# Combining a row's two maps one row ahead in differential attention, with mask and row extreme fused on VectorE

## The chip, the cores and the metric

The kernel runs on one core of a Trainium2 chip. The metric is the device time of one execution in microseconds (us); the kernel before takes 2557.42 us, the median of three runs (2555.79 to 2558.06). The engines are TensorE (PE, with its weight loads PEld), VectorE (DVE), ScalarE (ACT), GpSimd (POOL), and SyncE (SP), which issues most DMAs. Each engine works through its own list of instructions in order, and semaphores tie the lists together.

## The reference

A decoder trunk of two layers on 1024 tokens of width 1024. Layer 0 has four differential-attention heads and four forgetting-attention heads, layer 1 gated linear attention; each layer has a squared-ReLU MLP and an input gate. The change is in layer 0's attention:

```python
def diff_attention(q, k, v, lam):               # 4 heads, width 128, halves of 64
    scale = DIFF_HALF ** -0.5
    q1, q2 = q[..., :DIFF_HALF] * scale, q[..., DIFF_HALF:] * scale
    k1, k2 = k[..., :DIFF_HALF], k[..., DIFF_HALF:]
    def block(start):                           # 128 queries
        mask = kpos[None, :] <= qpos[:, None]
        s1 = jnp.einsum('bhqd,bhkd->bhqk', qb1, k1).astype(jnp.float32)
        s2 = jnp.einsum('bhqd,bhkd->bhqk', qb2, k2).astype(jnp.float32)
        a1 = jax.nn.softmax(jnp.where(mask, s1, -jnp.inf), axis=-1)
        a2 = jax.nn.softmax(jnp.where(mask, s2, -jnp.inf), axis=-1)
        w = (a1 - lam * a2).astype(v.dtype)
        return jnp.einsum('bhqk,bhkd->bhqd', w, v)

def forgetting_attention(q, k, v, log_f):       # 4 heads, width 128
    c = jnp.cumsum(log_f, axis=-1)
    def block(start):
        sc = jnp.einsum('bhqd,bhkd->bhqk', qb, k).astype(jnp.float32) * scale
        sc = sc + cb[..., :, None] - c[..., None, :]
        a = jax.nn.softmax(jnp.where(mask, sc, -jnp.inf), axis=-1)
        return jnp.einsum('bhqk,bhkd->bhqd', a.astype(v.dtype), v)
```

## The kernel before

All products run in split precision: an operand is kept as a rounded part (`_hi`, made by ACT) and a remainder (`_lo`, made by DVE), and a product is three matmuls (L771 to L773). Activations are stored transposed, 128 channels on the partitions, tokens in columns.

**Attention, head by head.** `attention(hd, diff, share, ...)` exists once per engine; the four differential heads come first, then the four forgetting heads. A head has 8 rows; row i is the 128 queries i*128 and on, with (i+1)*128 keys. In a differential head a row has two maps (mp 0 and 1), whose scores lie in the two halves of the PSUM tensor `s_ps`. The steps of a row, in a differential head:

- PE `scores(i, mp)`: two matmuls for each 512 keys (L859, L861), then one matmul of `ident_r` by `mask_r` (L867), which adds -1e30 above the diagonal in the last 128 columns. A forgetting head has one map, three product matmuls, one that subtracts the cumulative gate, and the same mask matmul. There are 4*8*2 + 4*8 = 96 mask matmuls.
- DVE `negmax(i, mp)` (L2115): the negated row maximum from `s_ps` into a column of `colc`.
- ACT `exps(i, mp)` (L1492): the exponential from `s_ps` to the buffer `prob`, with the row sum, which a second small instruction reads out.
- DVE `coefficients(i)`: reciprocals of the two sums (L2144), and the second times minus lambda (L2146).
- ACT multiplies map 0 by its coefficient (L1515, "scale" below); DVE combines the maps (L2167, `scalar_tensor_tensor`): this row of weights is announced by `w_ready`.
- PE `transposes(i)` (L883): 128x128 blocks into `to_ps[:, 0:512]`, one group of up to four blocks for rows 0 to 3, two groups for rows 4 to 7. ACT copies a group to `pt_hi` (L1533), DVE makes `pt_lo` from it (L2183) and announces it by `tr_lo`. All groups use the same PSUM bank, so PE waits at each group for the `tr_lo` of the group before.
- PE `values(c)`: for each two rows the product with the values; DVE copies the result out (L2120).

**What sets the order.** Between these steps PE does other work: `fill(point)` issues the projection of the next head in pieces of three matmuls (128x512, a piece below). How many pieces stand at which point is a table, `DIFF_SHARE`: 4 and 3 ahead of the rows, then four numbers for each row (after map 0's scores, after map 1's scores, between the transpose groups, after them): rows 4 to 6 have 1,2,3,1, then 1,1,3,1 and 1,1,2,1. DVE and ACT take the finished units of that projection at `take(point)`: DVE evacuates (L2054, L2057), ACT rounds the next weights (`whi`, L1406) and DVE makes their remainder (`wlo`, L2027). The last forgetting head has no next head; its filler is the output projection.

PE's program for row i is: scores(i+1, 0), fill, scores(i+1, 1), fill, values (even i from 2 on), transposes group 0, fill, transposes group 1, fill. In the iteration of row i, DVE does negmax(i+1, 0), combine of row i, negmax(i+1, 1), for i below 3 the coefficients of row i+1, the copy out of `values`, the `pt_lo` of row i, then for i from 3 on the coefficients of row i+1. ACT does scale of row i, exps(i+1, 0), for i below 3 exps(i+1, 1), the `pt_hi` of row i, and for i from 3 on exps(i+1, 1) behind them. Both maps of a row lie in `prob`, rows 0 to 3 in alternate halves of it (`row_place`).

Of the kernel before, what the change touches and what calls it, by code (L numbers as in the profile page):

```python
# [24 lines left out]
F32 = mybir.dt.float32  # L25
# [6 lines left out]
P = 128  # L32
# [30 lines left out]
MASKED = -1.0e30  # L63
# [241 lines left out]
def build_trunk(nc, x_t, p_t, panels, folds, gains, b_f, lam_vec, g_sub, w_gk, b_gk, g_on, out_t):  # L305
# [4 lines left out]
    with ctx:  # L310
# [58 lines left out]
        h, prob = m["h"], m["prob"]  # L369
        q_hi, q_lo, k_hi, k_lo, v_hi, v_lo = (m[n] for n in ("q_hi", "q_lo", "k_hi", "k_lo", "v_hi", "v_lo"))  # L370
# [14 lines left out]
        ident_r = sb("ident_r", [P, P], F32R)  # L385
        mask_f = zt[:, 0, 0:P]
# [3 lines left out]
        mask_r = sb("mask_r", [P, P], F32R)  # L390
        negones_r = sb("negones_r", [P, P], F32R)
# [6 lines left out]
        gl_r = sb("gl_r", [P, SEQ], F32R)  # L398
# [369 lines left out]
        def _(pe):  # L768
# [66 lines left out]
            def attention(hd, diff, share):  # L835
# [11 lines left out]
                def scores(i, mp):  # L847
                    keys = (i + 1) * P
                    bank_pair = mp if diff else i % 2
                    qs = slice(i * P, (i + 1) * P)  # L850
                    for c0 in range(0, keys, HALF):
                        c1 = min(keys, c0 + HALF)
                        out = s_ps[:, bank_pair, c0:c1]
                        if not diff and c0 and i >= 2 and GROUPS[i - 2] == 2:
                            pe.wait_ge(tr_lo, hd.times(GROUPS_HEAD).at(sum(GROUPS[:i - 1])))
                        if diff:

                            k_both = k_pair[mp][:, c0:c1]
                            nc.tensor.matmul(out, q_twice[mp][:, qs], k_both, start=True, stop=False,  # L859
                                             skip_group_check=True)  # L860
                            nc.tensor.matmul(out, q_rest[mp][:, qs], k_both, start=False, stop=False,  # L861
                                             skip_group_check=True)
                        else:
                            product(out, q_hi[:, qs], q_lo[:, qs], k_hi[:, c0:c1], k_lo[:, c0:c1], True, False)
                            nc.tensor.matmul(out, negones_r[:], cm[:, c0:c1], start=False,
                                             stop=False, skip_group_check=True)
                    nc.tensor.matmul(s_ps[:, bank_pair, i * P:keys], ident_r[:], mask_r[:], start=False,  # L867
                                     stop=True, skip_group_check=True).then_inc(scores_ready, 1)

                def transposes(i, done, between):  # L870
                    pe.wait_ge(w_ready, hd.times(NQT).at(i + 1))
                    for g in range(GROUPS[i]):
# [8 lines left out]
                        row = prob[:, 1, row_place(i, (i + 1) * P)] if diff else prob[:, i % 2]  # L881
# [60 lines left out]
            def gk_sums(hd, out=to_ps):  # L942

                pe.wait_ge(gk_w, hd.at(1))
                for half in range(2):
                    last = nc.tensor.matmul(out[:, half_cols(half)], wgk_h[:], gl_r[:, half_cols(half)],
                                            start=True, stop=True)
                last.then_inc(gk_sum, 1)
# [245 lines left out]
        def _(gp):  # L1194
# [17 lines left out]
            steps.link(nc.gpsimd.memset(mask_f, 0.0))  # L1212
            nc.gpsimd.affine_select(out=mask_f, in_=mask_f, compare_op=ALU.is_ge, fill=MASKED,
# [181 lines left out]
        def _(act):  # L1395
# [81 lines left out]
            def attention(hd, diff, share, following, next_diff):  # L1477
# [20 lines left out]
                A(v_hi[:].rearrange("p a n -> p (a n)"), to_ps[:], ACT.Copy).then_inc(v_hi_ready, 1)  # L1498
                if not diff:
# [5 lines left out]
                for i in range(NQT):  # L1505
# [4 lines left out]
                    if diff:  # L1510

                        n, c = (i + 1) * P, RL + 2 * (i % 2)
                        act.wait_ge(coef_ready, hd.times(2 * NQT).at(2 * i + 1))
                        row = prob[:, 0, row_place(i, n)]
                        A(row, row, ACT.Copy, scale=colc[:, c:c + 1]).then_inc(scaled_ready, 1)  # L1515
                    if ahead:
# [22 lines left out]
                    if 3 <= i < NQT - 1 and diff:  # L1539
                        exps(i + 1, 1)  # L1540
# [419 lines left out]
            A(ident_r[:], ident[:], ACT.Copy)  # L1960
            A(mask_r[:], mask_f, ACT.Copy)
            act.wait_ge(const_ready, 1)
            A(negones_r[:], ones[:], ACT.Copy, scale=-1.0).then_inc(ph_ready, 1)
# [50 lines left out]
        def _(dve):  # L2014
# [89 lines left out]
            def attention(hd, diff, share, following, next_diff):  # L2104
# [6 lines left out]
                def negmax(i, mp):  # L2111
# [3 lines left out]
                    V.tensor_reduce(colc[:, c:c + 1], s_ps[:, mp if diff else i % 2, 0:n], AX, ALU.max,  # L2115
                                    negate=True).then_inc(negmax_ready, 1)
# [31 lines left out]

                done = 0
                if diff:  # L2150
                    coefficients(0)
                else:
                    weights(0)
                for i in range(NQT):

                    n, c = (i + 1) * P, 2 * (i % 2)
# [6 lines left out]
                    if diff:  # L2163
                        dve.wait_ge(coef_ready, hd.times(2 * NQT).at(2 * i + 2))
                        dve.wait_ge(scaled_ready, hd.times(NQT).at(i + 1))
                        at = row_place(i, n)
                        V.scalar_tensor_tensor(prob[:, 1, at], prob[:, 1, at], colc[:, C2 + c + 1:C2 + c + 2],  # L2167
                                               prob[:, 0, at], ALU.mult, ALU.add).then_inc(w_ready, 1)
# [20 lines left out]
                    if diff and 3 <= i < NQT - 1:  # L2189
                        coefficients(i + 1)  # L2190
# [547 lines left out]
            V.memset(colc[:, QS:QS + DIFF_HEADS], 64 ** -0.5).then_inc(o_evacuated, 1)  # L2738
            V.memset(colc[:, QS + DIFF_HEADS:QS + HEADS], 128 ** -0.5)
# [62 lines left out]
            split_gates(Idx(DIFF_HEADS))  # L2802
            for hd in range(DIFF_HEADS):
# [16 lines left out]
            steps.link(V.tensor_copy(gl_r[:], gl_t[:]))  # L2820
            V.tensor_tensor(gl_r[P // 2:P], gl_t[P // 2:P], gl_r[P // 2:P], ALU.subtract)
# [139 lines left out]
```

## Time and profile before

| | |
|---|---|
| runs | 2557.42 us median (2555.79 to 2558.06) |
| profiled execution | 2556.47 us, span 2554.8 us |
| granted TensorE clock | 0.995 of 2.4 GHz, mean of the span |
| PE busy | 2507.0 us (98%) |
| DVE busy | 1860.1 us (73%) |
| ACT busy | 1155.7 us (45%) |
| differential heads | about 57 to 285 us, 57 us each |
| forgetting heads | about 285 to 501 us |

Busy time is the union of an engine's instructions. Consecutive matmuls overlap, so their pitch (start to start) is shorter than the duration shown. A time in brackets behind a row is how long the engine sat idle before it, and what ended that. "L867" is a line of the kernel before.

### The profile page before, as it was taken

The numbers are of one execution on the slowest core, as the hardware profiler recorded it, in microseconds if no ns is written. First come the engines' busy times: TensorE is split into PE (matmuls) and PEld (weight loads), VectorE is DVE, ScalarE is ACT, GpSimd is POOL, SyncE is SP. The second block draws the span as 40 slices with busy tenths as digits, with TensorE's granted clock in tenths as the row PEclk, the third lists the DMA queues.
The fourth block names the chain that finished last, engine by engine and source line by source line (L and its number), as shares of the span: only waits on it lengthen the run. The fifth ranks groups of instructions, "written<-read, shape, count | busy, mean of one in ns | idle before, by whom it ended". The sixth has DMA issues, their size and how long they took to land.

```text
span 2554.8 us, 32414 instructions
## 1 busy us (share of the span) xinstructions
PE 2507.0 (98%) x11924; PEld 2075.7 (81%) x11924; DVE 1860.1 (73%) x2578; ACT 1155.7 (45%) x1880; POOL 763.0 (30%) x566
## 2 busy tenths in 40 slices
PE   9999999899999999999999999999999999999998
PEld 7888888787888778887778888888788886888887
DVE  7777555657666789988675658675766669999866
ACT  6565433535444444444642334353534444444364
POOL 2000000033322266666420000002423225666542
PEclk9999999999999999999999999999999999999999
DMA  4001000123333433232231011113233343332222
GB/s 147 25 26 34 25 26 26 52 80 103 111 105 115 138 118 103 99 128 70 75 107 42 26 34 33 33 44 105 83 120 108 104 139 107 123 108 100 83 67 83
DMA packets 78689, 207.87 MB, mean 81 GB/s; under 512 B 8673, under 2 KB 10737, under 8 KB 78545
## 3 DMA queue, kind: packets, MB, share of 16 engines
q1 hardware_dynamic: 75552, 195.85, 23.0%
q0 software_dynamic: 2272, 7.77, 0.8%
q10 hardware_dynamic: 720, 2.36, 0.2%
q8 instruction: 87, 1.43, 0.2%
q14 instruction: 58, 0.47, 0.1%
HBM read 163.48 MB, written 42.47 MB: 81 GB/s over the span
## 4 chain that ended last, share of the span: by engine, by line
PE 81%; DVE 13%; ACT 3%; issue 2%; DMA 1%; POOL 1%; DVEq 0%; POOLq 0%; ACTq 0%; SPq 0%
PE gemm_ps L771 12%; PE gemm_ps L773 12%; PE gemm_ps L772 12%; PE s_ps L771 8%; PE s_ps L773 8%; PE s_ps L772 8%; PE to_ps L773 5%; PE to_ps L772 5%; PE to_ps L771 5%; PE s_ps L973 1%; DVE wlo L2450 1%; DVE b_blocks_lo L2547 1%; DVE a_blocks L2547 1%; PE to_ps L883 1%; DVE wlo L2027 1%
## 5 line engine op out<-in xcount | busy, mean ns | idle before, releaser
L771 PE MATMUL gemm_ps<-a_hi,whi 128*128 128x512 f32 x992 | 407.9, 411 | 6.1 <-DVE a_lo L2091 3.5
L773 PE MATMUL gemm_ps<-a_hi,wlo 128*128 128x512 f32 x992 | 388.2, 391 | 0.0
L772 PE MATMUL gemm_ps<-a_lo,whi 128*128 128x512 f32 x992 | 387.2, 390 | 0.0
L771 PEld LDWEIGHTS gemm_ps<-a_hi,whi 128*128 128x128 f32 x992 | 187.1, 189 | 41.6 <-DVE a_lo L2091 5.2
L773 PEld LDWEIGHTS gemm_ps<-a_hi,wlo 128*128 128x128 f32 x992 | 186.2, 188 | 41.2
L772 PEld LDWEIGHTS gemm_ps<-a_lo,whi 128*128 128x128 f32 x992 | 187.2, 189 | 31.4 <-issue 1.0
L2450 DVE TENSOR_TENSOR wlo<-wraw,whi 128x512 fp32r<-128x512 f32 (+1 forms) x204 | 181.9, 892 | 33.0 <-ACT whi L1676 32.5
L1676 ACT ACTIVATE whi<-wraw_a 128x512 fp32r<-128x512 f32 (+1 forms) x204 | 122.7, 602 | 179.6 <-PE s_ps L773 137.5
L2450 DVE TENSOR_TENSOR wlo<-wraw_a,whi 128x512 fp32r<-128x512 f32 (+1 forms) x204 | 176.0, 864 | 32.2 <-ACT whi L1676 31.1
L1304 POOL TENSOR_TENSOR hid_raw<-hid_raw 128x512 f32<-128x512 f32 x104 | 173.9, 1682 | 78.0 <-DVE a_blocks L2547 28.9
L771 PE MATMUL s_ps<-b_blocks_hi,whi 128*128 128x512 f32 x448 | 177.9, 397 | 8.5 <-DVE wlo L2450 8.3
L771 PE MATMUL s_ps<-a_blocks,whi 128*128 128x512 f32 x448 | 177.4, 396 | 6.0 <-issue 3.0
L772 PE MATMUL s_ps<-b_blocks_lo,whi 128*128 128x512 f32 x448 | 176.6, 394 | 0.0
L773 PE MATMUL s_ps<-b_blocks_hi,wlo 128*128 128x512 f32 x448 | 176.5, 394 | 0.0
L1228 POOL COPY sumsq<-zs 128x512 f32<-128x512 f32 x12 | 9.5, 802 | 558.1 <-ACT zs L1639 509.4
L773 PE MATMUL s_ps<-a_blocks,wlo 128*128 128x512 f32 x448 | 174.5, 389 | 0.0
L772 PE MATMUL s_ps<-a_blocks,whi 128*128 128x512 f32 x448 | 174.4, 389 | 0.0
L1676 ACT ACTIVATE whi<-wraw 128x512 fp32r<-128x512 f32 (+1 forms) x204 | 122.0, 598 | 92.7 <-PE to_ps L773 38.7
L2027 DVE TENSOR_TENSOR wlo<-wraw,whi 128x1024 fp32r<-128x1024 f32 x85 | 108.5, 1277 | 66.4 <-ACT whi L1406 65.8
L1231 POOL TENSOR_TENSOR sumsq<-sumsq,zs 128x512 f32<-128x512 f32 x76 | 103.0, 1382 | 152.8 <-ACT zs L1639 93.0
L1406 ACT ACTIVATE whi<-wraw 128x1024 fp32r<-128x1024 f32 x86 | 90.6, 1053 | 100.9 <-PE gemm_ps L773 80.4
L1289 POOL TENSOR_TENSOR wraw_a<-wraw_a 128x512 f32<-128x512 f32 (+1 forms) x68 | 97.9, 1440 | 112.7 <-DVE wlo L2450 112.7
(417 smaller groups left out, 6430.1 us busy)
## 6 DMA issues: line engine op xcount, KB each, us to landing
wraw<-panels SPq DMA_DIRECT2D x89, 512.0 KB, 3.6
wraw<-folds SPq DMA_DIRECT2D x60, 512.0 KB, 4.2
wraw_a<-folds SPq DMA_DIRECT2D x60, 512.0 KB, 4.3
hid_raw<-hidden SPq DMA_DIRECT2D x120, 256.0 KB, 3.7
hidden<-sumsq SPq DMA_DIRECT2D x64, 256.0 KB, 3.1
hidden<-zs SPq DMA_DIRECT2D x32, 256.0 KB, 2.1
hidden<-zt SPq DMA_DIRECT2D x32, 256.0 KB, 2.0
h<-x_t SPq DMA_DIRECT2D x12, 512.0 KB, 5.6
```

The costliest lines, as they stand in the source:

```text
L771: nc.tensor.matmul(out, hi_w, hi_x, start=start, stop=False, skip_group_check=True)
L772: nc.tensor.matmul(out, hi_w, lo_x, start=False, stop=False, skip_group_check=True)
L773: return nc.tensor.matmul(out, lo_w, hi_x, start=False, stop=stop, skip_group_check=True)
L883: last = nc.tensor.transpose(turned(i, g, diff)[:, (j - 4 * g) * P:(j - 4 * g + 1) * P], row[:, j * P:(j + 1) * P], ident[:])
L1231: nc.gpsimd.tensor_tensor(sumsq[:, half], sumsq[:, half], zs[:, half], ALU.add).then_inc(sq_added, 1)
L1289: nc.gpsimd.tensor_tensor(out, in0, in1, op).then_inc(w_sums_ready, 1)
L1304: nc.gpsimd.tensor_tensor(out, in0, in1, ALU.subtract).then_inc(t_ready, 1)
L1406: A(whi[:, p.parity], wraw[:, p.parity], ACT.Copy).then_inc(w_hi_ready, 1)
L1676: A(flat(blk(whi, layer, n, j)), w_src(n, j), ACT.Copy).then_inc(blk_hi_ready, 1)
L2027: V.tensor_tensor(wlo[:, p.parity], wraw[:, p.parity], whi[:, p.parity], ALU.subtract).then_inc(w_lo_ready, 1)
L2450: V.tensor_tensor(flat(blk(wlo, layer, n, j)), w_src(n, j), flat(blk(whi, layer, n, j)), ALU.subtract).then_inc(blk_lo_ready, 1)
L2547: V.tensor_tensor(lo, hid_src(s, X_BLOCK[j]), hi, ALU.subtract).then_inc(hid_lo_ready, 1)
```

## The change

Four edits.

1. The mask matmul is gone from `scores`. Queries are scaled by a negative factor, so `s_ps` holds negated scores, and the gate matmul uses `ones_r` in place of `negones_r`. A tensor `mask_row` (1024 columns: zeros, and 1e30 above the diagonal in the last 128) is built once by GpSimd.
2. `negmax` becomes one `tensor_tensor_reduce`: it adds `mask_row` to the row in `s_ps`, writes the row back to `s_ps`, and leaves the minimum in `colc`. It is issued as two instructions, the pass and the read-out of the result. ACT's exponential uses scale -1.
3. In differential heads the order changes on ACT and DVE: the exponentials of both maps of row i+1, its scaling and its combining now all stand ahead of `pt_hi` and `pt_lo` of row i. Map 1 of odd rows lies in a new tensor `second_row`, map 1 of even rows in `prob` as before, and `row_place` goes.
4. `gl_r` is replaced by `q2_rest`, and the scratch memory for DMA descriptors is halved.

```diff
@@ PE scores
-                            nc.tensor.matmul(out, q_rest[mp][:, qs], k_both, start=False, stop=False,
+                            last = nc.tensor.matmul(out, q_rest[mp][:, qs], k_both, start=False, stop=True,
...
-                    nc.tensor.matmul(s_ps[:, bank_pair, i * P:keys], ident_r[:], mask_r[:], start=False,
-                                     stop=True, skip_group_check=True).then_inc(scores_ready, 1)
+                    last.then_inc(scores_ready, 1)
@@ rows of map 1
+        def diff_row(i, n):
+            return second_row[:, 0:n] if i % 2 else prob[:, 1, 0:n]
@@ ACT attention
+                def scale(i):
+                    n, c = (i + 1) * P, RL + 2 * (i % 2)
+                    act.wait_ge(coef_ready, hd.times(2 * NQT).at(2 * i + 1))
+                    A(prob[:, 0, 0:n], prob[:, 0, 0:n], ACT.Copy, scale=colc[:, c:c + 1]).then_inc(scaled_ready, 1)
...
-                        if i > 0:
-                            act.wait_ge(w_ready, hd.times(NQT).at(i if i < 3 else i + 1))
+                        act.wait_ge(w_ready, hd.times(NQT).at(i + 1))
                         exps(i + 1, 0)
-                        if i < 3:
-                            exps(i + 1, 1)
+                        exps(i + 1, 1)
+                        scale(i + 1)
...
-                    if 3 <= i < NQT - 1 and diff:
-                        exps(i + 1, 1)
@@ DVE attention
-                    V.tensor_reduce(colc[:, c:c + 1], s_ps[:, mp if diff else i % 2, 0:n], AX, ALU.max,
-                                    negate=True).then_inc(negmax_ready, 1)
+                    row = s_ps[:, mp if diff else i % 2, 0:n]
+                    V.tensor_tensor_reduce(row, row, mask_row[:, SEQ - n:SEQ], 1.0, HUGE, ALU.add, ALU.min,
+                                           colc[:, c:c + 1]).then_inc(negmax_ready, 1)
...
+                def combine(i):
+                    n, c = (i + 1) * P, 2 * (i % 2)
+                    dve.wait_ge(coef_ready, hd.times(2 * NQT).at(2 * i + 2))
+                    dve.wait_ge(scaled_ready, hd.times(NQT).at(i + 1))
+                    V.scalar_tensor_tensor(diff_row(i, n), diff_row(i, n), colc[:, C2 + c + 1:C2 + c + 2],
+                                           prob[:, 0, 0:n], ALU.mult, ALU.add).then_inc(w_ready, 1)
...
-                    if diff:
...
-                        if i + 1 < NQT:
-                            negmax(i + 1, 1)
-                        if i < 3:
-                            coefficients(i + 1)
+                    if diff and i + 1 < NQT:
+                        negmax(i + 1, 1)
                     take(4 * i + 2)
+                    if diff and i + 1 < NQT:
+                        coefficients(i + 1)
+                        combine(i + 1)
                     if i % 2 == 0 and i >= 2:
                         evacuate(i // 2 - 1)
...
-                    if diff and 3 <= i < NQT - 1:
-                        coefficients(i + 1)
```

On DVE, in the first differential head at row 5, before:

```order
L2144 RECIPROCAL colc<-colc 128x2
L2146 TENSOR_TENSOR colc<-colc 128x1
L2115 TENSOR_REDUCE colc<-s_ps 128x1
L2167 SCALAR_TENSOR_TENSOR prob<-prob,colc 128x768
L2115 TENSOR_REDUCE colc<-s_ps 128x1
L2057 TENSOR_TENSOR k_raw<-gemm_ps,rstd 128x512
L2183 TENSOR_TENSOR pt_lo<-to_ps,pt_hi 128x4x128
L2183 TENSOR_TENSOR pt_lo<-to_ps,pt_hi 128x2x128
```

And on DVE at the same place in the kernel changed, where row 6 has 896 columns:

```order
L2110 ISA s_ps,colc<-s_ps,mask_row 128x896
L2110 ISA colc 128x1
L2110 ISA s_ps,colc<-s_ps,mask_row 128x896
L2110 ISA colc 128x1
L2051 TENSOR_TENSOR k_raw<-gemm_ps,rstd 128x512
L2139 RECIPROCAL colc<-colc 128x2
L2141 TENSOR_TENSOR colc<-colc 128x1
L2149 SCALAR_TENSOR_TENSOR prob<-prob,colc 128x896
L2181 TENSOR_TENSOR pt_lo<-to_ps,pt_hi 128x4x128
L2181 TENSOR_TENSOR pt_lo<-to_ps,pt_hi 128x2x128
```

Before, what is combined ahead of row 5's `pt_lo` is row 5 itself (768 columns); now it is row 6, with its coefficients, and the two halves of row 5's `pt_lo` stand behind it.

On ACT at the same row, before:

```order
L1515 ACTIVATE prob<-prob,colc 128x768
L1492 ACTIVATE prob,colc<-s_ps,colc 128x896
L1533 ACTIVATE pt_hi<-to_ps 128x4x128
L1533 ACTIVATE pt_hi<-to_ps 128x2x128
L1492 ACTIVATE prob,colc<-s_ps,colc 128x896
```

And on ACT now (x2 are the two maps of row 6):

```order
L1490 ACTIVATE prob,colc<-s_ps,colc 128x896 x2
L1497 ACTIVATE prob<-prob,colc 128x896
L1531 ACTIVATE pt_hi<-to_ps 128x4x128
L1531 ACTIVATE pt_hi<-to_ps 128x2x128
L1490 ACTIVATE prob,colc<-s_ps,colc 128x1024
```

The second exponential of row 6 and its scaling have moved from behind row 5's `pt_hi` to ahead of it.

On DVE at rows 1 and 2 of that head, before (`q_raw` is the evacuation of a unit of the next head's projection):

```order
L2115 TENSOR_REDUCE colc<-s_ps 128x1
L2144 RECIPROCAL colc<-colc 128x2
L2146 TENSOR_TENSOR colc<-colc 128x1
L2183 TENSOR_TENSOR pt_lo<-to_ps,pt_hi 128x128
L2054 SCALAR_TENSOR_TENSOR q_raw<-gemm_ps,colc,rstd 128x512
L2115 TENSOR_REDUCE colc<-s_ps 128x1
L2167 SCALAR_TENSOR_TENSOR prob<-prob,colc 128x256
```

And on DVE there now:

```order
L2110 ISA s_ps,colc<-s_ps,mask_row 128x256
L2110 ISA colc 128x1
L2139 RECIPROCAL colc<-colc 128x2
L2141 TENSOR_TENSOR colc<-colc 128x1
L2149 SCALAR_TENSOR_TENSOR second_row<-second_row,colc,prob 128x256
L2181 TENSOR_TENSOR pt_lo<-to_ps,pt_hi 128x128
L2048 SCALAR_TENSOR_TENSOR q_raw<-gemm_ps,colc,rstd 128x512
L2110 ISA s_ps,colc<-s_ps,mask_row 128x384
```

Row 1's combining, which stood behind the row extreme of row 2 (the last `TENSOR_REDUCE` shown), now stands ahead of row 0's `pt_lo`, of `q_raw` and of that row extreme. PE's own order is the same in both kernels but for the mask matmuls.

## Rows read from the trace of the kernel before

**Rows 1.** Second differential head's window: length, busy PE, PEld, DVE, ACT, POOL, clock, DMA.

```profile
117.00:174.00 57.00, 56.38 (x316) 48.07 (x315) 40.49 (x71) 33.94 (x62) 0.00 (x0) 1.00 0.09 29
```

**Rows 2.** Waits of PE from 50 to 500 us: total, times, longest.

```profile
PE s_ps L771 <- DVE pt_lo L2183: 3.0, 2, 1.8
PE to_ps L883 <- DVE prob L2137: 2.8, 1, 2.8
```

**Rows 3.** PE in order of time: start, duration, around mask matmuls and one wait.

```profile
113.86 0.28 PE L867 MATMUL s_ps<-mask_r,ident_r 128*128 128x128 f32 x1
113.97 0.45 PE L771 MATMUL gemm_ps<-a_hi,whi 128*128 128x512 f32 x1
...
132.89 0.33 PE L883 MATMUL to_ps<-ident,prob 128*128 128x128 f32 x1 [0.52 <-DVE prob L2167]
```

**Rows 4.** DVE from 50 to 500 us by form: busy and mean ns, idle before.

```profile
L2183 DVE TENSOR_TENSOR pt_lo<-to_ps,pt_hi 128x512 fp32r<-128x512 f32 x44 | 30.4, 690 | 23.1 <-ACT pt_hi L1533 22.7
L2115 DVE TENSOR_REDUCE colc<-s_ps 128x1 f32<-128x1024 f32 x12 | 14.6, 1220 | 6.6 <-PE s_ps L867 6.6
L2120 DVE COPY o_raw<-to_ps 128x256 f32<-128x256 f32 x32 | 13.5, 421 | 16.5 <-PE to_ps L773 16.3
L2126 DVE TENSOR_TENSOR v_lo<-to_ps,v_hi 128x1024 fp32r<-128x1024 f32 x8 | 9.8, 1225 | 13.2 <-ACT v_hi L1498 13.2
L2144 DVE RECIPROCAL colc<-colc 128x2 f32<-128x2 f32 x32 | 5.2, 162 | 13.5 <-ACT prob L1492 13.5
L2167 DVE SCALAR_TENSOR_TENSOR prob<-prob,colc 128x1024 f32<-128x1024 f32 x4 | 5.1, 1284 | 4.4 <-ACT prob L1515 4.4
L2167 DVE SCALAR_TENSOR_TENSOR prob<-prob,colc 128x896 f32<-128x896 f32 x4 | 4.6, 1142 | 0.0
```

**Rows 5.** ACT from 50 to 500 us by form.

```profile
L1492 ACT ACTIVATE prob<-s_ps,colc 128x1024 f32<-128x1024 f32 x12 | 13.4, 1115 | 18.4 <-DVE colc L2115 13.0 <-DVE prob L2167 5.4
L1515 ACT ACTIVATE prob<-prob,colc 128x1024 f32<-128x1024 f32 x4 | 4.6, 1152 | 2.6 <-DVE colc L2144 2.6
```

**Rows 6.** ACT in order of time at row 6's second map.

```profile
149.05 1.01 ACT L1492 ACTIVATE prob<-s_ps,colc 128x896 f32<-128x896 f32 x1
149.94 0.20 ACT L1492 ACTIVATION_READ_ACCUMULATOR prob<-s_ps,colc 128x1 f32 x1
150.38 1.05 ACT L1515 ACTIVATE prob<-prob,colc 128x896 f32<-128x896 f32 x1 [0.23 <-DVE colc L2144]
```

**Rows 7.** PE in order of time: last scores and second transpose groups, rows 4 to 6.

```profile
141.78 0.27 PE L883 MATMUL to_ps<-ident,prob 128*128 128x128 f32 x1
...
145.03 0.23 PE L867 MATMUL s_ps<-mask_r,ident_r 128*128 128x128 f32 x1
...
148.36 0.38 PE L883 MATMUL to_ps<-ident,prob 128*128 128x128 f32 x2
...
151.92 0.22 PE L867 MATMUL s_ps<-mask_r,ident_r 128*128 128x128 f32 x1
...
156.89 0.33 PE L883 MATMUL to_ps<-ident,prob 128*128 128x128 f32 x1
```

**Rows 8.** DVE in order of time: row 2's maximum, wlo, row 5's maximum.

```profile
124.88 0.54 DVE L2115 TENSOR_REDUCE colc<-s_ps 128x1 f32<-128x384 f32 x1
...
136.00 1.23 DVE L2027 TENSOR_TENSOR wlo<-wraw,whi 128x1024 fp32r<-128x1024 f32 x1 [0.37 <-ACT whi L1406]
...
137.41 0.95 DVE L2115 TENSOR_REDUCE colc<-s_ps 128x1 f32<-128x768 f32 x1
```

**Rows 9.** PE in order of time: map 0's scores of row 3.

```profile
126.25 0.50 PE L859 MATMUL s_ps<-k_hi,q_hi 128*128 128x512 f32 x1
```

**Rows 10.** Windows in the last forgetting head, columns as in the first group.

```profile
460.00:465.00 5.00, 3.06 (x9) 2.03 (x10) 3.97 (x10) 3.62 (x9) 0.00 (x0) 0.75 0.00 0
465.00:470.00 5.00, 5.00 (x26) 3.77 (x25) 2.04 (x6) 3.25 (x6) 0.00 (x0) 0.91 0.02 5
480.00:485.00 5.00, 4.05 (x21) 3.24 (x21) 3.83 (x8) 2.40 (x7) 0.00 (x0) 1.00 0.00 0
```

More of the change, by code:

```diff
@@ L62 @@
 LAM_INIT = 0.8 - 0.6 * 1.0
-MASKED = -1.0e30
+MASKED = 1.0e30
+HUGE = 3.0e38
 LOW_ROW = 32
@@ L860, in scores @@
                                              skip_group_check=True)
-                            nc.tensor.matmul(out, q_rest[mp][:, qs], k_both, start=False, stop=False,
-                                             skip_group_check=True)
+                            last = nc.tensor.matmul(out, q_rest[mp][:, qs], k_both, start=False, stop=True,
+                                                    skip_group_check=True)
                         else:
                             product(out, q_hi[:, qs], q_lo[:, qs], k_hi[:, c0:c1], k_lo[:, c0:c1], True, False)
-                            nc.tensor.matmul(out, negones_r[:], cm[:, c0:c1], start=False,
-                                             stop=False, skip_group_check=True)
-                    nc.tensor.matmul(s_ps[:, bank_pair, i * P:keys], ident_r[:], mask_r[:], start=False,
-                                     stop=True, skip_group_check=True).then_inc(scores_ready, 1)
+                            last = nc.tensor.matmul(out, ones_r[:], cm[:, c0:c1], start=False,
+                                                    stop=True, skip_group_check=True)
+                    last.then_inc(scores_ready, 1)
                 def transposes(i, done, between):
@@ L945, in gk_sums @@
                 for half in range(2):
-                    last = nc.tensor.matmul(out[:, half_cols(half)], wgk_h[:], gl_r[:, half_cols(half)],
+                    last = nc.tensor.matmul(out[:, half_cols(half)], wgk_h[:], q2_rest[:, half_cols(half)],
                                             start=True, stop=True)
@@ L1210, in _ @@
                                                    pattern=[[-1, DIFF_HEADS]], channel_multiplier=1))
-            steps.link(nc.gpsimd.memset(mask_f, 0.0))
-            nc.gpsimd.affine_select(out=mask_f, in_=mask_f, compare_op=ALU.is_ge, fill=MASKED,
+            steps.link(nc.gpsimd.memset(mask_row[:], 0.0))
+            diagonal = mask_row[:, SEQ - P:SEQ]
+            nc.gpsimd.affine_select(out=diagonal, in_=diagonal, compare_op=ALU.is_ge, fill=MASKED,
                                     base=0, pattern=[[-1, P]], channel_multiplier=1).then_inc(gp_const, 1)
@@ L1959, in _ @@
             act.wait_ge(gp_const, 1)
-            A(ident_r[:], ident[:], ACT.Copy)
-            A(mask_r[:], mask_f, ACT.Copy)
             act.wait_ge(const_ready, 1)
-            A(negones_r[:], ones[:], ACT.Copy, scale=-1.0).then_inc(ph_ready, 1)
+            A(ones_r[:], ones[:], ACT.Copy).then_inc(ph_ready, 1)
             w_hi(Idx(2))
@@ L2151, in attention @@
                     coefficients(0)
+                    combine(0)
                 else:
@@ L2736, in _ @@
             V.memset(ones[:], 1.0).then_inc(const_ready, 1)
-            V.memset(colc[:, QS:QS + DIFF_HEADS], 64 ** -0.5).then_inc(o_evacuated, 1)
-            V.memset(colc[:, QS + DIFF_HEADS:QS + HEADS], 128 ** -0.5)
+            V.memset(colc[:, QS:QS + DIFF_HEADS], -(64 ** -0.5)).then_inc(o_evacuated, 1)
+            V.memset(colc[:, QS + DIFF_HEADS:QS + HEADS], -(128 ** -0.5))
             V.memset(colc[:, EPSC:EPSC + 1], EPS)
```

36 lines of the change are left out of this document (11 added, 25 removed).

## The prediction

> **What bounds the kernel now.** I read the windows first. In a differential head PE is busy 56.38 of 57 us at full clock, DVE 40.49 and ACT 33.94 [rows 1]: PE sets the pace, and whatever DVE and ACT do is free as long as PE never meets its result late. Then PE's waits, and PE in order of time. In a differential head PE waits once for a noticeable time, 0.52 us for the combined weights of row 3 [rows 3]. The last forgetting head has no projection to fill in; there the longest single wait is 2.8 us, and two waits for `pt_lo` make 3.0 us [rows 2]. So there are two questions: what PE is spared, and whether results that were in time still are. For the second I read the chains on ACT and DVE against PE's own program [rows 4 to 9].
>
> **PE: the mask matmuls.** A mask matmul starts at 113.86 and the next matmul at 113.97 [rows 3]: 0.11 us each. There are 16 in a differential head, 1.76 us, and 8 in a forgetting head, 0.88 us; 96 make 10.6 us. The duration shown, 0.28 us, is not what is gained, because matmuls overlap. Only the pitch is won, and only where PE does not wait afterwards.
>
> **DVE: the price of the fused pass.** The trace has no pass that reads and writes PSUM and also leaves a minimum. It cannot be much cheaper than the plain reduction, 1.220 us for 1024 columns; the nearest row is the subtraction that reads PSUM and SBUF, 1.225 us for 1024 [rows 4]. I take the pass at the reduction's duration, and add 0.16 us for the read-out, the price of a DVE instruction on two columns [rows 4]. Below, the read-out could be hidden (0); above, the pass could take two cycles where these take one, 2.4 us. Two extra instructions of 0.16 us in a row are no burden by themselves, since DVE is idle 16 of 57 us; they count where they stand in a chain.
>
> The Trainium skill, "Vector Engine (DVE) Microarchitecture Reference", section "Points that are easy to get wrong", speaks against the fused form: an instruction of that shape with two non-bf16 SBUF sources runs at half throughput, because both read ports are taken and none is left for the accumulator. Here one source is in PSUM, so the rule does not apply as written, and no row of this trace has an accumulator on DVE; by the one the sum below stands, by the other it is that of the half-speed rival.
>
> **The new order: what now stands ahead of `pt_lo`.** Both engines work in order, and `pt_lo` of row i now stands behind the whole of row i+1: fused pass on map 1, exponential, reciprocal, scaling on ACT, combining, and on even rows the copy out. PE needs `pt_lo` of the first transpose group of rows 4 to 6 before it may issue the second, because both go to one PSUM bank. Ahead of that it has only its filler.
>
> - Row 5. PE issues the last matmul of row 6's scores at 145.03, ends it at 145.26, and reaches the second transpose group at 148.36 [rows 7]: 3.1 us. The chain for 896 columns: fused pass 1.09 (between 0.95 at 768 [rows 8] and 1.22 at 1024 [rows 4]) and read-out 0.16; exponential with its sum 1.09 (149.05 to 150.14) and 0.24 until ACT scales, which is the reciprocal with its two handovers; scaling 1.05 [rows 6]; combining 1.14 and `pt_lo` 0.69 [rows 4]; three more handovers at 0.04, 0.12. Sum 5.6 us. PE waits 5.6 - 3.1 = 2.5 us where it waited for nothing.
> - Row 6. From 152.14 to 156.89 [rows 7], 4.75 us. The chain for 1024: 1.22 + 0.16, exponential 1.115 + 0.09, 0.24, scaling 1.15, combining 1.28, copy 0.42, `pt_lo` 0.69 [rows 4, 5], handovers 0.12: 6.5 us. PE waits 1.7 us.
> - Row 4. DVE is busy with `wlo` until 137.23, and row 5's reduction starts only at 137.41 [rows 8]. From there, for 768 columns: two fused passes with read-outs 2.22, exponential 0.99, 0.24, scaling 0.94, combining 1.01, copy 0.42, `pt_lo` 0.69, handovers 0.12: 6.6 us, so 144.0 against the second group at 141.78 [rows 7], 2.2 us. But `wlo` starts later as well: ahead of it now stands row 4's chain. PE ends row 4's scores a good 0.5 us ahead of the 132.89 of [rows 3], at 132.37 by the 0.52 us of idle time; for 640 columns 0.97 + 0.88 + 0.24 + 0.83 + 0.88, `pt_lo` 0.69, an evacuation 0.74 and handovers lead to 137.7, and `wlo` to 138.9, 1.7 us after 137.23. Together 3.9 us; I take 4.0, since PE arrives a little earlier without its masks.
> - Rows 0 to 3. Here the fillers are short, and so are the passes. Before, row 2's maximum ran from 124.88 to 125.42 [rows 8]; with the exponential for 384 columns, 0.67, it ended 0.1 us ahead of PE's use at 126.25 [rows 9]. Now scaling and combining of row 1 (0.51 + 0.47, handovers 0.08) and three read-outs (0.48) come first, and one more read-out is in the chain itself: 1.7 us later, 1.6 us of wait. The same addition gives 0.5 us for row 0's transposes, 0.9 for the first `values`, 1.3 for row 3's transposes and 0.7 for row 5's scores, which stand behind row 3's `pt_lo`. Sum 5.0 us; these are the least certain, 3.5 to 6.
>
> A differential head gets 5.0 + 4.0 + 2.5 + 1.7 = 13.2 us of new waits, and loses 1.76 us of masks and the 0.5 us wait for row 3: +10.9 us. Four heads: +44.
>
> **The clock.** After the 2.8 us wait in the last head the granted clock fell to 1.2 GHz: 0.75 in one window of 5 us and 0.91 in the next make 3.4 us at half [rows 10]. The wait of at most 1.8 us around 480 us was not followed by that, 1.00 [rows 2, 10]. So I expect a fall after the waits in row 4 and row 5, not after those in row 6 or the early rows. In 3.4 us at half PE does 1.7 us less; the next chain starts that much later, so it is paid in full: 2 * 1.7 * 4 = +14 us.
>
> **Forgetting heads.** Their order is unchanged. Of 4 * 0.88 = 3.5 us of masks, 2.6 us are won in the three heads with filler; the read-out adds 8 * 0.16 us to a DVE list that is idle over a third of the time. In the last head PE follows DVE, 1.3 us of read-outs against 0.9 us of masks: about +0.5. Together -2 us. The longer mask memset, the copies that ACT no longer makes at the start, and the smaller DMA scratch lie beside the input projection and the MLP; I cost them at nothing, at worst 1 us each.
>
> **Sum.** The profiled execution took 2556.47 us; +44 +14 -2 gives 2612.5. The median of the runs is 0.95 us above that execution; I say 2613 us. Its own range is 2600 to 2628.
>
> **Rivals.**
> - *The clock holds.* The waits come, but in pieces that do not let it fall (row 4's by half its size, say). For it: waits up to 1.8 us did not. Against it: 4.0 us is well above 2.8. 2556.5 + 44 - 2 + 1 = 2599 us, and 2588 if the early rows wait as little as 3.5 us and the read-out is hidden (about 0.1 us for each of a dozen read-outs in a head).
> - *Fused pass at half speed.* One pass more in each chain, 0.13 us per 128 columns: 4.7 us over rows 1 to 7 for one map, and up to twice that where DVE itself is late: +5 to +9 us a head, a third fall of the clock in each, +5 us in the last head. 2613 + 28 + 7 + 5 = 2653 us.
> - *Faster.* The chain does not reach PE: pass, exponential, scaling and combining must get through in the 3.1 us that row 5 leaves. It decides on one length: exponential, scaling, combining and `pt_lo` alone are 4.0 us by their rows, so this takes a filler that I have overlooked. It would win 10.6 us of masks and 2 us of waits: 2544 us.
>
> **Chances.** Forecast 0.67; the clock holds 0.16; half speed 0.10; faster 0.05; near no change 0.02, where both kinds of error meet. A measurement of this kernel can tell 0.2%, 5 us, from no change. Slower 0.93, same 0.02, faster 0.05. The range leaves out the faster case and most of the half-speed one: 2584 to 2645 us.
>
> **What would show it.** In the profile after: no mask matmul; PE waiting for `pt_lo` at the second transpose group of rows 4, 5, 6 for about 4, 2.5 and 2 us in each differential head, and for map 0's exponential of row 2 for 1.6 us; heads of 68 to 72 us in place of 57; granted clock below 1 in the differential heads; DVE and ACT idle in turn, with `scaled` and `coef` as releasers. The fused pass should read 1.2 to 1.3 us at 1024 columns with a read-out of 0.1 to 0.2 behind it. The prediction is wrong if the heads stay at 57 us or fall, that is, if `pt_lo` is ready before the second group although row i+1 is combined ahead of it.

## The result, and the profile after

The changed kernel takes 2608.29 us (median of 4 runs, 2604.70 to 2610.46) against 2557.74 us in the runs of the kernel before beside it: ratio 1.0199, 95% interval 1.0186 to 1.0212. The forecast was 2613 us, 2584 to 2645. The profiled execution of the changed kernel took 2606.75 us, its span 2605.1 us, 50.3 us longer than the span before.

First the windows: a stretch of 70 us in the second differential head, answering to [rows 1]; then windows of 5 us at attention rows 4 and 5 of the first head, and longer ones there in the second, third and fourth (same columns; the clock is the last number but two).

```profile
130.00:200.00 70.00, 58.52 (x296) 47.85 (x295) 41.28 (x87) 34.04 (x62) 0.00 (x0) 0.95 0.08 23
90.00:95.00 5.00, 3.54 (x10) 3.00 (x11) 1.95 (x5) 0.28 (x1) 0.00 (x0) 0.66 0.00 0
95.00:100.00 5.00, 4.53 (x23) 3.45 (x21) 2.93 (x7) 3.31 (x6) 0.00 (x0) 1.00 0.00 0
100.00:105.00 5.00, 3.15 (x9) 2.58 (x10) 2.18 (x3) 0.81 (x2) 0.00 (x0) 0.66 0.00 0
160.00:180.00 20.00, 15.98 (x69) 13.27 (x70) 9.92 (x19) 6.89 (x13) 0.00 (x0) 0.83 0.00 1
230.00:250.00 20.00, 15.72 (x56) 12.68 (x57) 9.99 (x17) 6.07 (x11) 0.00 (x0) 0.74 0.00 0
300.00:310.00 10.00, 6.41 (x26) 5.40 (x27) 5.42 (x11) 3.67 (x8) 0.00 (x0) 0.83 0.04 18
```

DVE and ACT work as long per head as before (41.3 and 34.0 us against 40.5 and 33.9), and PE works about two us more, at a mean clock of 0.95. What is new is the time in which PE does nothing, 11.5 us, and a clock of 0.66 in each of two windows of 5 us, that is 3.4 us at 1.2 GHz each time. The longer windows have 6.8, 10.4 and 3.4 us of it.

The waits of PE from 50 to 560 us (total, times, longest), answering to [rows 2]:

```profile
PE to_ps L880 <- DVE pt_lo L2181: 34.8, 16, 3.7
PE s_ps L857 <- ACT prob L1490: 6.9, 8, 1.4
PE to_ps L880 <- DVE prob L2132: 3.6, 4, 2.9
PE s_ps L769 <- DVE pt_lo L2181: 3.3, 2, 2.0
PE gemm_ps L769 <- DVE a_lo L2085: 2.3, 2, 2.0
PE to_ps L769 <- DVE pt_lo L2181: 2.3, 4, 0.6
PE to_ps L880 <- DVE prob L2149: 1.9, 4, 0.7
```

The first, second and the last two rows stand in the differential heads: 34.8 + 6.9 + 2.3 + 1.9 = 45.9 us. Of the last kind the kernel before had as much, at row 3's transposes, where it now stands at row 0's:

```profile
PE to_ps L883 <- DVE prob L2167: 2.1, 4, 0.5
```

So 43.8 us are new. The other three rows are the forgetting heads, above all the last one, and what follows: 9.2 us against 8.1 before. In order of time, PE's waits in the second differential head (start, duration; in brackets the wait and what ended it), answering to [rows 3]:

```profile
136.27 0.33 PE L880 MATMUL to_ps<-ident,prob 128*128 128x128 f32 x1 [0.40 <-DVE prob L2149]
...
141.28 0.50 PE L857 MATMUL s_ps<-k_hi,q_hi 128*128 128x512 f32 x1 [1.39 <-ACT prob L1490]
...
143.76 0.39 PE L769 MATMUL to_ps<-pt_hi,v_hi 128*128 128x256 f32 x1 [0.59 <-DVE pt_lo L2181]
...
148.67 0.63 PE L880 MATMUL to_ps<-ident,second_row 128*128 128x128 f32 x4 [0.98 <-DVE pt_lo L2181]
...
150.36 0.50 PE L857 MATMUL s_ps<-k_hi,q_hi 128*128 128x512 f32 x1 [0.35 <-ACT prob L1490]
...
161.71 0.33 PE L880 MATMUL to_ps<-ident,prob 128*128 128x128 f32 x1 [3.72 <-DVE pt_lo L2181]
...
172.12 0.44 PE L880 MATMUL to_ps<-ident,second_row 128*128 128x128 f32 x2 [2.31 <-DVE pt_lo L2181]
...
183.69 0.55 PE L880 MATMUL to_ps<-ident,prob 128*128 128x128 f32 x3 [1.71 <-DVE pt_lo L2181]
```

Five short waits in rows 0 to 3 (3.7 us) and three long ones at the second transpose group of rows 4, 5 and 6 (7.7 us). What PE waits for in row 5 is seen on DVE:

```profile
166.64 1.10 DVE L2110 CUSTOM_DVE_ANT_0 s_ps<-s_ps,mask_row 128x896 f32<-128x896 f32 x1 [1.61 <-PE s_ps L859]
167.66 0.14 DVE L2110 DVE_READ_ACCUMULATOR2_ANT colc<- 128x1 f32 x1
167.66 0.69 DVE L2051 TENSOR_TENSOR k_raw<-gemm_ps,rstd 128x512 f32<-128x512 f32 x1
168.97 0.17 DVE L2139 RECIPROCAL colc<-colc 128x2 f32<-128x2 f32 x1 [0.62 <-ACT prob L1490]
169.17 0.16 DVE L2141 TENSOR_TENSOR colc<-colc 128x1 f32<-128x1 f32 x1
170.32 1.15 DVE L2149 SCALAR_TENSOR_TENSOR prob<-prob,colc 128x896 f32<-128x896 f32 x1 [0.99 <-ACT prob L1497]
171.39 0.68 DVE L2181 TENSOR_TENSOR pt_lo<-to_ps,pt_hi 128x512 fp32r<-128x512 f32 x1
```

From the fused pass at 166.64, which PE's last score matmul released, to the end of `pt_lo` at 172.07 there are 5.4 us, in which DVE waits for ACT and ACT for DVE in turn. PE issues its last filler matmul at 169.42. It had issued the transposes of row 5's first group by 167.5, but `pt_lo` of this group stands behind row 6's combining, and its `pt_hi` on ACT behind row 6's scaling.

DVE by form from 50 to 560 us (busy and mean ns, idle before), answering to [rows 4]:

```profile
L2110 DVE CUSTOM_DVE_ANT_0 s_ps<-s_ps,mask_row 128x1024 f32<-128x1024 f32 x12 | 14.8, 1233 | 15.1 <-PE s_ps L859 8.7 <-PE s_ps L863 6.3
L2110 DVE DVE_READ_ACCUMULATOR2_ANT colc<- 128x1 f32 x96 | 13.6, 142 | 0.0
L2110 DVE CUSTOM_DVE_ANT_0 s_ps<-s_ps,mask_row 128x896 f32<-128x896 f32 x12 | 13.2, 1100 | 16.1 <-PE s_ps L859 11.6 <-PE s_ps L863 4.4
```

The fused pass is as fast as the plain reduction (1233 against 1220 ns at 1024 columns), with 0.14 us for the read-out.

Head by head, from the start of one value transpose to the next (lines L913 and L910): the differential heads take 70.6, 70.4, 71.5 and 68.5 us where they took 57.2, 56.9, 57.0 and 56.9, together +53.0. From the first forgetting head on to the last wait for `a_lo` (287.48 to 501.07 before, 340.36 to 549.69 after) it is 4.3 us less. Together +48.7. The other 1.6 us of the 50.3 appear only in layer 1. There ACT waits for a weight DMA, where it waited for none in the kernel before (1701.60), and PE waits 0.90 us for `a_lo` behind it; the rest comes later, in the MLP:

```profile
1751.30 1.06 ACT L1404 ACTIVATE whi<-wraw 128x1024 fp32r<-128x1024 f32 x1 [0.99 <-DMA wraw<-panels]
```

### The profile page after: what moved, and what is told of

It reads as the page before. It is cut to its first block, busy times and chain, and to the rows that moved or that the text cites. A ratio compares the mean times of both kernels' runs of the same rounds, so it can differ in the third digit from the quotient of the medians.

```text
span 2605.1 us, 32322 instructions
## 1 busy us (share of the span) xinstructions
PE 2509.8 (96%) x11828; PEld 2069.2 (79%) x11828; DVE 1864.8 (72%) x2674; ACT 1157.4 (44%) x1878; POOL 764.8 (29%) x566
## 4 chain that ended last, share of the span: by engine, by line
PE 75%; DVE 16%; ACT 5%; issue 2%; DMA 1%; POOL 1%; DVEq 0%; SPq 0%; ACTq 0%; POOLq 0%
PE gemm_ps L769 11%; PE gemm_ps L771 11%; PE gemm_ps L770 11%; PE s_ps L769 8%; PE s_ps L771 7%; PE s_ps L770 7%; PE to_ps L771 4%; PE to_ps L770 4%; PE to_ps L769 4%; PE s_ps L970 1%; DVE wlo L2446 1%; DVE wlo L2021 1%; ACT prob L1490 1%; DVE b_blocks_lo L2543 1%; DVE a_blocks L2543 1%
```

## The experiments

The change has two separable halves: the mask matmuls and the fused pass (edits 1 and 2), and the order (edit 3). My theory was that the order costs nearly all, in two ways: the waits themselves, because `pt_lo` of row i stands behind the combining of row i+1, and the fall of the clock that they bring. The rivals were that the fused pass is what makes the chains late, that the clock's share is small, or that any order with the row ahead costs the same, whatever PE has to do meanwhile.

**One half each.** `e1_old_order` has edits 1 and 2 with the order of before, `e2_order_alone` the new order with mask matmuls and plain reduction. Edit 4 stays in both.

```diff
@@ e1_old_order, against the changed kernel (ACT; DVE alike)
-                        exps(i + 1, 1)
-                        scale(i + 1)
+                        if i < 3:
+                            exps(i + 1, 1)
...
@@ e2_order_alone, against the changed kernel
-                    V.tensor_tensor_reduce(row, row, mask_row[:, SEQ - n:SEQ], 1.0, HUGE, ALU.add, ALU.min,
-                                           colc[:, c:c + 1]).then_inc(negmax_ready, 1)
+                    V.tensor_reduce(colc[:, c:c + 1], s_ps[:, mp if diff else i % 2, 0:n], AX, ALU.max,
+                                    negate=True).then_inc(negmax_ready, 1)
...
```

> The changed kernel with the order of before in the differential heads (rows in halves of one buffer, combining of row i behind the maximum of row i+1, second exponential behind pt_hi for rows 3 to 6); the mask matmuls stay out and the fused pass stays in. Theory (the order is the cause): no wait for pt_lo at the second transpose groups of rows 4 and 5, heads of about 57 us, granted clock 1.00 in the heads, time 2550 to 2558 us, because the 1.8 us of masks won in a head come back in part as waits for the weights, into whose chain the read-out has come. Rival (the fused pass is the cause, by its read-out or its write to PSUM): more than 2580 us.

> The kernel before with the new order alone: mask matmul and plain row maximum stay, a second buffer for map 1 of odd rows. Theory (the order is the cause): waits of about 3.6, 2.2 and 1.6 us for pt_lo in rows 4, 5 and 6 of each differential head, two falls of the clock in a head, heads of 69 to 71 us, 2600 to 2612 us. Rival (the fused pass is the cause): below 2580 us.

Measured: `e1_old_order` 2556.55 us, ratio 0.9995 (0.9986 to 1.0004); `e2_order_alone` 2603.99 us, ratio 1.0192 (1.0175 to 1.0208). The order alone costs what the whole change costs, and edits 1 and 2 alone gain nothing that can be measured. The profiles agree: the four differential heads of `e2_order_alone` take 46.3 us more than before with four stretches of 3.4 us at half clock, those of the changed kernel 53.0 us with eight; less 1.7 us for each stretch that is 39.5 and 39.4 us. PE's long waits in the second head of `e2_order_alone`:

```profile
162.00 0.33 PE L882 MATMUL to_ps<-ident,prob 128*128 128x128 f32 x1 [3.38 <-DVE pt_lo L2183]
...
170.97 0.69 PE L882 MATMUL to_ps<-ident,second_row 128*128 128x128 f32 x2 [2.19 <-DVE pt_lo L2183]
...
182.51 0.55 PE L882 MATMUL to_ps<-ident,prob 128*128 128x128 f32 x3 [1.59 <-DVE pt_lo L2183]
```

They are 0.12 to 0.34 us shorter than in the changed kernel. With the early ones, PE's waits in this head are 9.6 us against 11.5 there: 1.8 us, about what the masks were booked at. So in the new order too what PE is spared comes back as waits; whether the read-outs have a part in that, no run shows. Why edits 1 and 2 alone gain so little shows PE in the second head of `e1_old_order`, against the one wait of 0.52 us in [rows 3]:

```profile
122.99 0.33 PE L881 MATMUL to_ps<-ident,prob 128*128 128x128 f32 x1 [0.39 <-DVE prob L2156]
...
129.22 0.55 PE L881 MATMUL to_ps<-ident,prob 128*128 128x128 f32 x3 [0.16 <-DVE prob L2156]
...
133.29 0.66 PE L881 MATMUL to_ps<-ident,prob 128*128 128x128 f32 x4 [0.82 <-DVE prob L2156]
```

In rows 0 to 3 PE gets there sooner and waits for the weights, 1.37 us in place of 0.52. That is half of what the masks give. The other half comes back in pauses that the profile doesn't list as waits, since the matmul ahead still shows as running, as at row 1's transposes and row 2's scores, before (up to 126.25 in [rows 9]) and now:

```profile
125.82 0.39 PE L773 MATMUL gemm_ps<-a_hi,wlo 128*128 128x512 f32 x1
126.05 0.38 PE L883 MATMUL to_ps<-ident,prob 128*128 128x128 f32 x2
```

```profile
125.72 0.40 PE L772 MATMUL gemm_ps<-a_hi,wlo 128*128 128x512 f32 x1
126.11 0.44 PE L881 MATMUL to_ps<-ident,prob 128*128 128x128 f32 x2
126.54 0.50 PE L858 MATMUL s_ps<-k_hi,q_hi 128*128 128x512 f32 x1
```

From start to start, 0.23 and 0.20 us have become 0.39 and 0.43. Matmul by matmul against the kernel before, PE gains 1.8 us in this head and loses 1.8 us, at the transposes of rows 0 to 5 and at row 2's scores. Heads take 57.2, 56.9, 56.9 and 56.8 us, as before; the three forgetting heads with filler fall from 57.0, 57.0 and 56.1 to 56.1, 56.1 and 55.4. In this one profile the gain of 2.2 us is still there at 1690 us and gone at the end, as 1.6 us also went in the changed kernel: 1.3 us with the same wait of ACT for a weight DMA, 1.34 us here, the rest in layer 1's MLP. That wait, of 1.0 to 1.5 us, stands in the profiles of `e4_ptlo_first`, `e5_early_filler` and `e7_filler_between` as well, and not in those of the other four runs or of the kernel before. What brings it isn't shown.

**The clock's share.** `e3_busy_waits` is the changed kernel with 12 and 7 matmuls of no use, into a PSUM bank that nobody reads at that time, ahead of the second transpose group of rows 4 and 5.

```diff
                             between()
+                            busy(i)
...
+    def busy(i):
+        if diff and i in (4, 5):
+            u = (hd.times(3) + (PLAN[0]["heads"] + 3)).times(2)
+            b = 1 if i == 4 else 0
+            pe.wait_ge(unit_free, u.at(2 if i == 4 else 3))
+            for _ in range(12 if i == 4 else 7):
+                nc.tensor.matmul(gemm_ps[:, b], ones_r[:], a_hi[:, 0, half_cols(0)], start=True, stop=True, ...)
```

> The changed kernel with 12 and 7 idle matmuls of 128x512 by 128x128 in front of the second transpose group of rows 4 and 5 of the differential heads, into the projection bank that is free then; they are 2.7 and 1.6 us at full clock and lie inside the waits of 3.7 and 2.3 us, so that PE is idle for under 1 us. Theory (the fall of the clock is paid in full): no half clock in the differential heads, each wait for pt_lo reduced to under 1 us, time 8 * 1.7 = 14 us lower than the changed kernel's 2608, about 2595 us, although PE has 76 matmuls more. Rival (the half clock falls into time that is waited anyway): 2606 to 2610 us.

Measured: 2596.02 us, ratio 1.0149 (1.0134 to 1.0165), so 12.3 us less than the changed kernel by doing more. The windows that had the clock at 0.66:

```profile
90.00:95.00 5.00, 4.04 (x20) 3.08 (x19) 2.77 (x5) 1.25 (x3) 0.00 (x0) 1.00 0.00 0
...
100.00:105.00 5.00, 4.28 (x21) 3.23 (x20) 3.11 (x5) 0.48 (x3) 0.00 (x0) 1.00 0.02 3
```

Full clock, and in all four heads so; the waits at the second transpose groups of rows 4 and 5 are down to 0.99 and 0.72 us in the second head, so the added matmuls lie inside them. The falls were a cost of their own, on top of the waits. The Trainium skill, "TensorE: Matmul & The Clock Gate", Part 1, says that "the default state is throttled, and activity releases the throttle"; this run agrees.

**The place of `pt_lo`.** `e4_ptlo_first` keeps both exponentials of row i+1 ahead, but puts `pt_hi` and `pt_lo` of row i ahead of scaling and combining row i+1.

```diff
@@ DVE, to behind pt_lo of row i (on ACT, scale(i + 1) goes behind pt_hi in the same way)
-                    if diff and i + 1 < NQT:
-                        coefficients(i + 1)
-                        combine(i + 1)
...
+                    if diff and i + 1 < NQT:
+                        coefficients(i + 1)
+                        combine(i + 1)
```

> The changed kernel with pt_hi and pt_lo of row i ahead of scaling and combining row i+1, on ACT and DVE; the maxima and exponentials of row i+1 stay ahead of them. Theory (what stands ahead of pt_lo is what PE waits for): scaling and combining, 2.2 us at 896 columns, leave the chain; the waits of rows 4, 5 and 6 fall to about 2.5, 1 and 0.5 us and those of the early rows stay or grow a little, the clock falls at most once in a head, 2575 to 2590 us. Rival (the waits come from the exponentials and the maxima, which stay): less than 8 us below 2608.

Measured: 2587.31 us, ratio 1.0119 (1.0102 to 1.0135). The long waits in its second head:

```profile
156.78 0.33 PE L880 MATMUL to_ps<-ident,prob 128*128 128x128 f32 x1 [2.17 <-DVE pt_lo L2179]
...
164.43 0.44 PE L880 MATMUL to_ps<-ident,second_row 128*128 128x128 f32 x2 [1.08 <-DVE pt_lo L2179]
...
173.04 0.55 PE L880 MATMUL to_ps<-ident,prob 128*128 128x128 f32 x3 [0.36 <-DVE pt_lo L2179]
```

Scaling and combining in front of `pt_lo` make 1.2 to 1.6 us of each of these waits; the fused passes and exponentials of row i+1 are what is still in front. Of the eight stretches of 3.4 us at half clock in the differential heads, two are left.

**More filler where PE waits.** `e7_filler_between` is the changed kernel with its order, and seven pieces of projection moved from row 7 to between the transpose groups of rows 4 to 6.

```diff
-DIFF_SHARE = Share([4, 3] + [1, 2, 0, 1] + [1, 1, 0, 0] + [1, 0, 0, 1] * 2 + [1, 2, 3, 1] + [1, 1, 3, 1] +
-                   [1, 1, 2, 1] + [8, 1, 3, 1], 6)
+DIFF_SHARE = Share([4, 3] + [1, 2, 0, 1] + [1, 1, 0, 0] + [1, 0, 0, 1] * 2 + [1, 2, 6, 1] + [1, 1, 5, 1] +
+                   [1, 1, 4, 1] + [2, 1, 2, 1], 6)
```

> The changed kernel with three projection pieces of 0.68 us more between the two transpose groups of rows 4, 5 and 6 in each differential head (6, 5, 4 in place of 3, 3, 2), two more between row 7's groups fewer, the rest taken from row 7's first place. Theory (PE waits for pt_lo because the filler between the groups is too short for the chain that now stands ahead of it): the waits of 3.7, 2.3 and 1.7 us shrink to about 1.7, 0.3 to 0.9 and 0 to 0.4, the falls of the clock behind row 5 go, and the whole takes 2575 to 2590 us. Rival (the order costs by what DVE and ACT do in sequence, whatever PE has to do meanwhile: the waits come back in row 7 and at the scores): 2600 to 2608 us.

Measured: 2581.49 us, ratio 1.0089 (1.0076 to 1.0103), 26.8 us less than the changed kernel by the table alone. In its second head:

```profile
156.68 0.33 PE L880 MATMUL to_ps<-ident,prob 128*128 128x128 f32 x1 [1.67 <-DVE pt_lo L2181]
...
165.54 0.44 PE L880 MATMUL to_ps<-ident,second_row 128*128 128x128 f32 x2 [0.95 <-DVE pt_lo L2181]
...
175.98 0.55 PE L880 MATMUL to_ps<-ident,prob 128*128 128x128 f32 x3 [0.84 <-DVE pt_lo L2181]
```

3.72 became 1.67 with three pieces more (3 times 0.68 us is 2.04), 2.31 became 0.95 with two more (1.36); row 6 got back 0.87 of its 1.36, which leaves 0.84 where I expected at most 0.4. No fall of the clock is left in the differential heads. So the wait is the chain less the filler in front of it, as the prediction reckoned it, and the rival that the order costs the same whatever PE does has fallen. The heads still take 63.1 us: the early waits, 3.6 us a head, are untouched. No run takes those apart; in `e4_ptlo_first`, without scaling and combining in front of `pt_lo`, they are 3.9 us.

**What the masks are worth.** `e5_early_filler` is `e1_old_order` with one piece more ahead of the transposes of rows 0 and 3; `e6_filler_control` is the kernel before with the same table; `e8_forget_only` is the kernel before with the fused pass in the forgetting heads alone.

```diff
@@ e5_early_filler against e1_old_order, e6_filler_control against the kernel before
-DIFF_SHARE = Share([4, 3] + [1, 2, 0, 1] + [1, 1, 0, 0] + [1, 0, 0, 1] * 2 + ... + [8, 1, 3, 1], 6)
+DIFF_SHARE = Share([4, 3] + [1, 3, 0, 1] + [1, 1, 0, 0] + [1, 0, 0, 1] + [1, 1, 0, 1] + ... + [6, 1, 3, 1], 6)
@@ e8_forget_only against the kernel before (DVE; PE leaves out the mask matmul in forgetting heads)
...
+                    row = s_ps[:, mp if diff else i % 2, 0:n]
+                    if diff:
+                        V.tensor_reduce(colc[:, c:c + 1], row, AX, ALU.max, negate=True).then_inc(negmax_ready, 1)
+                        return
+                    V.tensor_tensor_reduce(row, row, mask_row[:, SEQ - n:SEQ], 1.0, HUGE, ALU.add, ALU.min,
+                                           colc[:, c:c + 1]).then_inc(negmax_ready, 1)
```

> Masks out and fused pass in, order of before (the kernel of the run e1_old_order), and one projection piece of 0.68 us more ahead of the transposes of row 0 and of row 3 in each differential head, taken from row 7. Theory (the masks gain nothing in differential heads because PE then waits there for the weights of rows 0 and 3, about 1.2 us a head): these waits go, a head takes 56.0 to 56.3 us in place of 57, the whole 2551 to 2553 us. Rival (the gain is lost elsewhere, or the later pieces shift when units are finished and DVE and ACT take them): the waits move to another row, and the time stays at 2555 to 2558 us.

> The kernel before with the same two pieces moved and nothing else, as a control for the run beside it. Theory: the 0.5 us wait for the weights of row 3 goes in each differential head, -2 us, 2555 to 2556 us, within the measurement of no change; what the run beside it gains beyond that is the masks'. Rival (the table alone makes the gain): as fast as the run beside it.

> The kernel before with the mask matmul replaced by the fused pass in the four forgetting heads alone; the differential heads keep their mask matmul, plain reduction and order. Theory: three of these heads have filler and win 8 masks of 0.11 us each, the last one about nothing or the 1.7 us of its clock fall: -2.5 to -4 us, 2553 to 2555 us. Rival (read-outs and waits take it back here as well): 2557 us.

Measured: `e5_early_filler` 2554.21 us, ratio 0.9981 (0.9972 to 0.9990); `e6_filler_control` 2556.38 us, 0.9994 (0.9985 to 1.0003); `e8_forget_only` 2555.09 us, 0.9989 (0.9980 to 0.9998). The heads of `e5_early_filler` take 56.7, 56.4, 56.4 and 56.4 us, those of the control 56.7, 56.7, 56.6 and 56.6: I had expected 56.0 to 56.3, and the masks bring not 1.76 us a head but 0.2 to 0.3, in the first none. PE's waits in the second head of `e5_early_filler`:

```profile
128.60 0.55 PE L881 MATMUL to_ps<-ident,prob 128*128 128x128 f32 x3 [0.16 <-DVE prob L2156]
...
135.79 0.50 PE L858 MATMUL s_ps<-k_lo,q_lo 128*128 128x512 f32 x1 [0.40 <-ACT prob L1491]
...
157.17 0.55 PE L881 MATMUL to_ps<-ident,prob 128*128 128x128 f32 x3 [0.62 <-DVE pt_lo L2188]
```

The waits of 0.39 and 0.82 us are gone, and smaller ones stand at row 2's transposes, the next scores and row 6; the rival, that waits move, was half right (the control has 0.20 us at those scores and 0.40 in row 6). In the forgetting heads the gain is plain: 56.1 us in place of 57.0, the 0.87 us of eight masks. `e8_forget_only` gets all of that gain without touching a differential head, and `e5_early_filler` has the lowest median of all that were run, though its interval overlaps with that of `e8_forget_only`.

## Why the prediction was right

| step | forecast, us | measured, us |
|---|---|---|
| waits in rows 0 to 3, a head | 0.5 + 1.6 + 0.9 + 1.3 + 0.7 = 5.0 | 0.40 + 1.39 + 0.59 + 0.98 + 0.35 = 3.7 |
| wait in row 4 | 4.0 | 3.72 |
| wait in row 5 | 2.5 | 2.31 |
| wait in row 6 | 1.7 | 1.71 |
| clock, four heads | 8 times 3.4 us at half, +14 | 8 times 3.4 us; 12.3 by `e3_busy_waits` |
| forgetting heads | -2 | -4.3 |
| fused pass at 1024, read-out | 1.22, 0.16 | 1.233, 0.142 |
| whole change | +55.6 | +50.6 |

- *What bounds the kernel.* That PE sets the pace and any late result is paid in full held: the changed kernel's time follows PE's waits, in every run here.
- *The long waits.* Counting the chain row by row and taking off what PE still has in front of it gave each wait within 0.3 us, and `e7_filler_between` moved the second term by itself with the result that this sum gives. The row 5 chain was reckoned at 5.6 us and took 5.4, that of row 4 at 6.6 and took 6.2 (155.44 to 161.65): the read-outs, booked at 0.16 us each, overlap the row behind them.
- *The early waits.* Mis-sized, 3.7 us for 5.0, each one by 0.1 to 0.4 us. I added read-outs and one row's scaling and combining to the times of before as if all of it came behind the last result. The read-outs did not (as in the DVE rows shown, the next row starts with them); that part of the rest ran while DVE would have waited anyway is not shown apart. That is 5 us of the whole. The bound of 3.5 to 6 held them.
- *The clock.* The forecast put a fall behind rows 4 and 5 and none elsewhere. Eight times 3.4 us at half came, by the windows two in the first and in the second head, three in the third (two of them on end, 6.8 us) and one in the fourth; each cost 1.7 us. That their number came out as forecast is in part luck: `e2_order_alone`, with waits only 0.1 to 0.3 us shorter, had two, one, none and one. The rival that the clock holds is out: `e3_busy_waits` is what it would have been, 2596 us, where I had put it at 2599.
- *Forgetting heads.* Three with filler gained 2.5 us (forecast 2.6). The last one gained 1.8 us where I forecast a loss of 0.5: its longest wait grew to 2.89 us as reckoned, but was not followed by a fall of the clock this time. That is luck of one execution: in `e1_old_order` the same 2.89 us were followed by 3.4 us at half, and this head took 43.4 us where it took 41.7 here and 43.5 before.
- *The masks in differential heads.* The step "only where PE does not wait afterwards" stood in the text, and then 1.76 us a head were booked in full. With the old order they brought 0 to 0.3 us a head (`e1_old_order`, `e5_early_filler`), and in the new order nothing against `e2_order_alone`. It did little harm to the sum, because the waits were forecast 1.7 us a head too long (13.2 for 11.5). The two errors have opposite signs, so that a head, without the clock, came to +9.9 us for the forecast +10.9; that is luck.
- *Half speed.* Out: 1233 ns at 1024 columns and 303 at 128, 1.04 ns a column. The rule of the Trainium skill, "Vector Engine (DVE) Microarchitecture Reference", section "Points that are easy to get wrong", on two SBUF sources was not met here, with one source in PSUM, and no run shows an accumulator with both in SBUF. The combining has both there, without an accumulator, and is not slow either, 1285 ns at 1024 columns:

```profile
L2149 DVE SCALAR_TENSOR_TENSOR second_row<-second_row,colc,prob 128x1024 f32<-128x1024 f32 x4 | 5.1, 1285 | 4.4 <-ACT prob L1497 4.4
```

## What to carry to other kernels

Where one engine sets the pace and the others work through lists in order, price a reordering by what now stands in front of the result that the pacing engine needs next, and take off the work that this engine still has: the difference is the wait, and more filler at that place buys it back, here one for one in two rows of three. Work taken off the pacing engine is worth its pitch only where the next result is ready earlier as well; where results are just in time it returns as a wait. When waits of 2 us and more appear on TensorE, count the clock apart from the waits; here it was a quarter of the loss.

## What the runs showed of the hardware that I had not expected

- The length of a wait does not alone decide whether the clock falls. With nearly the same waits the changed kernel had eight stretches at half clock in its differential heads and `e2_order_alone` four. In the last forgetting head 2.75 us were followed by 3.4 us at half in the kernel before [rows 10], 2.89 us in the same place of the changed kernel were not; in `e2_order_alone` 3.38 us in row 4 of the second head were not, and 2.19 us in its row 5 were. In `e4_ptlo_first` waits of 2.2 us in row 4 were followed by a fall in two heads of four. What else decides stays open.
- The fused pass is issued as two instructions, and the next instruction's row starts together with the read-out's (167.66 for both above), so its 0.14 us hardly hold DVE up.
